# Two scatter sums instead of one, and pad rows dropped, in a mixture-of-experts encoder

## The chip, the cores and the metric

The kernel runs on one core of a Trainium2 chip. The metric is the device time of one execution in microseconds; lower is better.

## What is computed

A bidirectional encoder of two layers over 512 tokens of width 1024, in float32. Layer 0 mixes by Fourier transform and grouped attention, layer 1 by spatial gating. Each layer ends with a mixture of 64 experts, of which each token takes 8:

```
def moe_ffn(x, router_w, router_b, w_gate, w_up, w_down, sh_gate, sh_up, sh_down):
    ...
    _, eidx = lax.top_k(jnp.where(emask, sel, -jnp.inf), TOP_K)
    ...
    def expert_block(args):
        toks, rw, e = args
        xb = x_pad[toks]
        hb = jax.nn.silu(xb @ w_gate[e]) * (xb @ w_up[e])
        return (hb @ w_down[e]) * rw[:, None].astype(xb.dtype)
    ...
    routed = jax.ops.segment_sum(yb.reshape(P, D), row_tok, num_segments=T + 1)[:T]
    shared = (jax.nn.silu(xt @ sh_gate) * (xt @ sh_up)) @ sh_down
    return (routed + shared).reshape(B, S, D)
```

The residual update around it is x <- LayerNorm(alpha * x + sublayer(x)).

## The kernel before

Each engine runs its own instruction stream, written out by hand; semaphores order the streams. In a layer, the mixer and the router come first. Then a loop over the 64 experts runs in steps of one expert, four steps (a quad) to an iteration.

SP loads the weights of one expert (3 MB) into a ring of four slots; the load of expert n + 4 starts when the second product (`down`) of expert n is done. POOL (GpSimd) gathers the tokens of an expert, up to 96 rows, from the tensor `tokens` in memory into `xperm` (`gather`, three indirect DMAs on L1550), four experts ahead. Rows past the expert's count have an index that is out of bounds, and the gather drops them. VectorE turns the gathered rows (`turn_tokens`, L1305), builds the choice matrices for later experts (`choose`, L1250), and multiplies gate by up (L1322). TensorE runs `gate_up` for expert n, then `down` for expert n - 1; at the start of a quad it also computes the slot table of the next one. ACT and VectorE each scale one half of the result into one of two buffers `ysb` (`half_out`, L965 and L1313).

POOL then adds the result rows into the layer's sum `acc[l]` in memory (`scatter`, L1571), by an indirect DMA that accumulates. POOL's order is: gather of expert n + 4, scatter of expert n, gather of expert n + 5, and so on. The scatter of expert n waits for the scatter of expert n - 2 (same buffer), for both halves of the result, and for the scatter of expert n - 1, because both add into the same rows of the same sum. The helper `by_rows` (L1525 to L1533) reads the expert's count and branches to a scatter of 64, 80 or 96 rows; rows past the count are added into 96 spare rows behind the sum's 512.

After the last scatter POOL signals `acc_ready`; ACT loads the sum into `xperm` in four tiles of 128 tokens (L991), VectorE adds tile 0 to the residual `xres` (L1157), POOL adds tiles 1 to 3 (L1594), and VectorE normalises tile by tile (L1109 to L1123). At the start of the program POOL writes zeros into the sums (L1603); ACT waits for these before it loads the first router (L1025).

Of the kernel before, what the change touches and what calls it, by code (L numbers as in the profile page):

```python
# [8 lines left out]
F32 = mybir.dt.float32  # L9
# [3 lines left out]
ALU = mybir.AluOpType  # L13
# [4 lines left out]
P = 128  # L18
D = 1024
T = 512  # L20
NT = T // P
# [11 lines left out]
E = 64  # L33
# [9 lines left out]
DEPTH = 2  # L43


NB = 96
QUADS = E // 4
ROW_STEPS = (NB, 80, 64)
# [23 lines left out]
def build(nc, t, out):  # L72

    with ExitStack() as ctx:
# [8 lines left out]
        xres = sb("xres", [P, NT, D])  # L83
        xperm = sb("xperm", [P, NT, D])
# [17 lines left out]
        work = sb("work", [P, 13000])  # L102
        zeros = work[:, 12864:12864 + P]

        def carve(*sizes):
# [15 lines left out]
        _, qkv_w, rot_w, qkT_w, aT_w, fw_w, gain_w, sm_w, tmp_w = carve(  # L121
            96, NT * QKV_WIDTH, NT * 640, 5 * T, 4 * T, 1024, 128, 96, 1280)
# [58 lines left out]

        xg = xperm[:].rearrange("p t d -> p (t d)")[:, 0:4 * 8 * NB].rearrange("p (b k c) -> p b k c", b=4, c=256)
        of_xg, of_rows = xperm[:, 0, :], xperm[:, 1, :]
        xT_w = xT[:].rearrange("p j t -> p (j t)")
        sh_down = xT_w[:, 0:2048].rearrange("p (c d) -> p c d", c=FC)
        xgT = xgT_w.rearrange("p (b j s) -> p b j s", b=2, j=NK)
# [13 lines left out]


        xs = [nc.dram_tensor(f"tokens{l}", [T, D], F32).ap() for l in range(DEPTH)]
        acc = [nc.dram_tensor(f"sum{l}", [T + NB, D], F32).ap() for l in range(DEPTH)]


        def rings(item, lo, hi):
# [212 lines left out]
        def overflow_pool(pool, l):  # L419

            landed = pool.alloc_register(f"of_landed{l}")
            pool.reg_mov(landed, 0)

            def body(s, e, q):
                pool.reg_add(landed, landed, 16)
                dma_count = pool.snap(landed)
                pool.wait_ge(s["of_ix"], q * 4 + 4)
                pool.sem_inc(pool_tick, 1)
                pool.indirect_dma_start(out=of_xg[0:NB, :], out_offset=None, in_=xs[l],
                                        in_offset=bass.IndirectOffsetOnAxis(ap=of_idx[0:NB, :], axis=0),  # L430
                                        bounds_check=T - 1, oob_is_err=False).then_inc(s["of_gat_dma"], 16)
                pool.wait_ge(s["of_gat_dma"], dma_count)
                pool.sem_inc(s["of_gat"], 1)
                pool.wait_ge(s["of_y"], q + 1)
                pool.sem_inc(pool_tick, 1)
                pool.indirect_dma_start(out=acc[l], out_offset=bass.IndirectOffsetOnAxis(ap=of_idx[0:NB, :], axis=0),
                                        in_=ysb[0:NB, 0, :], in_offset=None, bounds_check=T + NB - 1, oob_is_err=True,
                                        compute_op=ALU.add).then_inc(s["of_sc_dma"], 16)
                pool.wait_ge(s["of_sc_dma"], dma_count)
                pool.sem_inc(s["of_sc"], 1)  # L440

            overflow(pool, l, [("of_gat", 1), ("of_sc", 1)], body)
# [3 lines left out]
        def _(sp):  # L446
# [75 lines left out]
                load_owin(n)  # L522
            overflow_sp(sp, 0)
            sp.sem_inc(counts_read, 1)
            sp.wait_ge(acc_in[NT - 1], 16)
            load_owin(3)
            sp.wait_ge(v_mm, NT)
            load_wout(IT_OWOUT, "o_w_out", 0)
# [377 lines left out]
        def _(act):  # L906
# [38 lines left out]
            def moe(l):  # L945
                norm_and_turn(2 * l + 1)
                act.wait_ge(ln_done, (2 * l + 2) * NT)
                load_norm(2 if l == 0 else 5)
                act.wait_ge(lg_mm, l + 1)
                nc.scalar.activation(scores, ps[:, 0, 0:NT * E].rearrange("p (t e) -> p t e", t=NT), ACT.Sigmoid)\  # L950
                    .then_inc(sg_done, 1)
                for c in range(FC):
                    act.wait_ge(shg_mm, 4 * l + c + 1)
                    nc.scalar.activation(sh_sil[:, c, :], ps[:, 1 + c, :], ACT.Silu).then_inc(sh_silu, 1)

                act.wait_ge(shg_mm, 4 * (l + 1))
                act.dma_start(sh_down, t["sh_w_down"][l].rearrange("(p c) d -> p c d", c=FC)).then_inc(sh_down_in, 16)
                base = l * E

                def half_out(m, b, first):  # L960

                    act.wait_ge(down_mm, m + (base + 1))
                    if not first:
                        act.wait_ge(scattered[b], (m - b) * 8 + 16 * (l * E // 2))
                    nc.scalar.activation(ysb[0:NB, b, 512:1024], ps[0:NB, 5, :], ACT.Copy,  # L965
                                         scale=w_slot[0:NB, bass.ds(m, 1)]).then_inc(y_act, 1)

                def expert_step(n, u, first):
                    b = u % 2
                    act.wait_ge(g_mm, n + (base + 1))  # L970
                    if not (first and u < 2):
                        act.wait_ge(h_done, n + (base - 1))
                    nc.scalar.activation(sil[:, b, :], ps[:, 2, 0:FC * NB], ACT.Silu).then_inc(silu_done, 1)  # L973
                    if not (first and u == 0):
                        half_out(n - 1, 1 - b, first and u < 3)

                def quad(q, first):
                    act.wait_ge(idx_done, q + (l * QUADS + 1))
                    for u in range(SLOTS):
                        expert_step(q * SLOTS + u, u, first)  # L980

                quad(0, True)
                with act.Fori(1, QUADS - 1) as q:
                    quad(q, False)
                quad(QUADS - 1, False)
                half_out(E - 1, 1, False)
                overflow_act(act, l)

                act.wait_ge(acc_ready, l + 1)
                for tt in range(NT):  # L990
                    act.dma_start(xperm[:, tt, :], acc[l][tt * P:(tt + 1) * P, :]).then_inc(acc_in[tt], 16)  # L991

            norm_and_turn(0)
            act.wait_ge(ln_done, NT)
# [30 lines left out]
                act.dma_start(router, t["router_w"][l].rearrange("(p j) e -> p j e", j=NK)).then_inc(router_in, 16)  # L1025
                act.dma_start(rb_w, t["router_b"][l].partition_broadcast(P)).then_inc(router_in, 16)

            act.wait_ge(acc_out, 16 * DEPTH * (NT + 1))
            load_router(0)


# [69 lines left out]
        def _(dve):  # L1101
# [50 lines left out]
            def sum_ready(l):  # L1152

                def tile(tt):
                    if tt == 0:
                        dve.wait_ge(acc_in[0], 16 * (l + 1))
                        nc.vector.tensor_tensor(xres[:, 0, :], xres[:, 0, :], xperm[:, 0, :], ALU.add).then_inc(first_sum, 1)  # L1157
                        dve.wait_ge(first_sum, l + 1)
                    else:
                        dve.wait_ge(acc_sum, l * (NT - 1) + tt)  # L1160
                return tile

            def bc(ap, shape):
# [347 lines left out]
        def _(pool):  # L1511
            step = Steps(pool, pool_step)

            def moe(l):
# [45 lines left out]
                def scatter(n, u, first):  # L1560
                    b = u % 2
                    if not (first and u < 2):
                        pool.wait_ge(scattered[b], (n - b) * 8 + 16 * (l * E // 2))
                    pool.tensor_copy(idx_cur[0:NB, u:u + 1], idx_tab[0:NB, bass.ds(n, 1)]).then_inc(row_cp, 1)
                    pool.wait_ge(row_cp, n + (base + 1))
                    pool.wait_ge(y_dve, n + (base + 1))
                    pool.wait_ge(y_act, n + (base + 1))
                    if not (first and u == 0):
                        pool.wait_ge(scattered[1 - b], (n - u) * 8 + (16 * ((u + 1) // 2) + 16 * (l * E // 2)))
                    pool.sem_inc(pool_tick, 1)  # L1570
                    by_rows(n, ROW_STEPS, ROW_STEPS[1:], lambda rows: pool.indirect_dma_start(  # L1571
                        out=acc[l], out_offset=bass.IndirectOffsetOnAxis(ap=idx_cur[0:rows, u:u + 1], axis=0),
                        in_=ysb[0:rows, b, :], in_offset=None, bounds_check=T + NB - 1, oob_is_err=True,
                        compute_op=ALU.add).then_inc(scattered[b], 16))

                for u in range(SLOTS):
                    gather(u, u, True, 0)
# [12 lines left out]
                pool.sem_inc(acc_ready, 1)  # L1590
                pool.wait_ge(sh_y, 2 * NT * (l + 1))
                for tt in range(1, NT):
                    pool.wait_ge(acc_in[tt], 16 * (l + 1))
                    pool.tensor_tensor(xres[:, tt, :], xres[:, tt, :], xperm[:, tt, :], ALU.add).then_inc(acc_sum, 1)  # L1594


            pool.memset(zeros, 0.0).then_inc(zero_set, 1)
# [2 lines left out]
            for l in range(DEPTH):  # L1600
                for lo in range(0, T + NB, P):
                    hi = min(lo + P, T + NB)
                    pool.dma_start(acc[l][lo:hi, :].rearrange("p (a c) -> p a c", a=8),  # L1603
                                   zeros[0:hi - lo, :].unsqueeze(1).to_broadcast([hi - lo, 8, P])).then_inc(acc_out, 16)
            pool.dma_start(bconsts[:], t["bconsts"]).then_inc(bconst_in, 16)
            pool.dma_start(tok_all[:], t["tok_all"]).then_inc(bconst_in, 16)
            pool.wait_ge(acc_out, 16 * DEPTH * (NT + 1))
            moe(0)
            moe(1)

# [66 lines left out]
```

## Time and profile before

| what | value |
|---|---|
| median of 3 runs | 1889.8 us (1880.75 to 1891.06) |
| the profiled execution | 1889.03 us |
| its span | 1887.1 us |
| TensorE matmul busy | 1753.0 us, 93% of the span |
| VectorE, ACT, POOL busy | 630.7, 245.8, 667.9 us |
| mean granted TensorE clock | 0.967 |

The profiled execution lies within the runs. Its span is the time between its first and last instruction, about 2 us less than its own time. The engine names are PE (TensorE), PEld (its weight loads), DVE (VectorE), ACT (ScalarE), POOL (GpSimd) and SP (SyncE). A busy share is a mean over stages with different limits, so the stage has to be looked at to know what a change there is worth.

### The profile page before, as it was taken

How to read it: one execution, taken by the hardware profiler on the slowest of the kernel's cores; microseconds unless marked ns; L12 is line 12 of the kernel's file. 1: busy time of each engine (PE TensorE's matmuls, PEld its weight loads, DVE VectorE, ACT ScalarE, POOL GpSimd, SP SyncE). 2: the span in 40 equal slices, each digit the busy share in tenths (PEclk: the TensorE clock that was granted, in tenths of full speed). 3: DMA queues.
4: the chain of work that ended last, by engine and by line, in shares of the span. 5: the costliest groups of instructions: out<-in, count | busy, mean ns of one | idle time of the engine just before them, and what ended most of it. 6: DMA issues, size and time to landing. Idle time of an engine off the chain costs nothing.

```text
span 1887.1 us, 49501 instructions
## 1 busy us (share of the span) xinstructions
PE 1753.0 (93%) x19916; PEld 1188.1 (63%) x19917; DVE 630.7 (33%) x1320; ACT 245.8 (13%) x457; POOL 667.9 (35%) x800
## 2 busy tenths in 40 slices
PE   6999998999999999999939999899999999999991
PEld 4576556667767667677614455666777767677770
DVE  4634353322332223222142244433223222233214
ACT  0045120101111011011102112000011101110110
POOL 0200004445554555544320000444455544545532
PEclk9999999999999999999969999999999999999996
DMA  7440045999999999999941224389999999999983
GB/s 286 112 161 1 22 179 198 328 353 371 386 382 383 351 378 369 369 378 381 346 143 67 89 101 186 142 320 345 365 388 374 384 366 379 365 389 388 373 273 106
DMA packets 102808, 532.14 MB, mean 282 GB/s; under 512 B 19484, under 2 KB 21276, under 8 KB 52816
## 3 DMA queue, kind: packets, MB, share of 16 engines
q1 hardware_dynamic: 65808, 435.58, 57.7%
q0 software_dynamic: 31568, 81.34, 17.1%
q10 hardware_dynamic: 5360, 14.20, 2.1%
q8 instruction: 52, 0.85, 0.2%
q14 instruction: 20, 0.16, 0.0%
HBM read 492.15 MB, written 49.61 MB: 287 GB/s over the span
## 4 chain that ended last, share of the span: by engine, by line
DMA 41%; PE 41%; issue 9%; POOLq 4%; DVE 2%; POOL 1%; ACTq 0%; ACT 0%; DVEq 0%; SPq 0%
PE ps L542 39%; DMA sum<-work 38%; POOLq L1525 3%; DMA xperm<-tokens,work 3%; PE ps L802 1%; PE ps L557 1%; POOL xperm L1550 1%; DVE xres L1120 1%; POOLq L1531 1%; DMA lnp<-in_ln_in_b 0%; DVE work L1109 0%; DVE xres L1123 0%; POOL sum L1571 0%; POOL work L1545 0%; DMA xperm<-sum 0%
## 5 line engine op out<-in xcount | busy, mean ns | idle before, releaser
L542 PEld LDWEIGHTS ps<-work,ring 128*64 128x64 f32 x16384 | 697.2, 141 | 98.4 <-issue 83.4
L542 PE MATMUL ps<-work,ring 128*64 128x96 f32 x16384 | 721.0, 250 | 11.2 <-DVE work L1305 10.0
L542 PE MATMUL ps<-ring,work 128*96 128x512 f32 (+1 forms) x1152 | 526.3, 601 | 6.4 <-DVE work L1313 4.8
L1550 POOL DMA_INDIRECT xperm<-tokens,work x384 | 397.0, 1034 | 198.6 <-POOL work L1545 109.3
L1571 POOL DMA_INDIRECT sum<-work x128 | 188.7, 1474 | 483.5 <-issue 464.5
L542 PEld LDWEIGHTS ps<-ring,work 128*96 128x96 f32 (+1 forms) x1152 | 182.0, 166 | 262.3 <-issue 248.4
L1322 DVE TENSOR_TENSOR work<-work,ps 128x192 f32<-128x192 f32 x128 | 45.3, 354 | 606.0 <-PE ps L542 463.7
L1305 DVE STREAM_TRANSPOSE work<-xperm 128x768 f32<-128x768 f32 x128 | 125.0, 977 | 204.9 <-DMA xperm<-tokens,work 204.9
L965 ACT ACTIVATE work<-ps,work 96x512 f32<-96x512 f32 x128 | 87.5, 684 | 807.8 <-PE ps L542 770.2
L542 PE MATMUL ps<-ring,xT 128*128 128x512 f32 (+1 forms) x384 | 156.2, 565 | 0.3 <-DVE xT L1463 0.3
L1518 POOL DMA_DIRECT2D tokens<-xperm x8 | 4.4, 555 | 395.3 <-ACT xperm L926 395.3
L542 PE MATMUL ps<-xT,ring 128*128 128x512 f32 (+2 forms) x352 | 139.9, 555 | 0.0
L542 PE MATMUL ps<-work 128*96 (+4 forms) x928 | 115.3, 253 | 25.1 <-DVE work L1250 24.9
L1313 DVE TENSOR_SCALAR work<-ps,work 96x512 f32<-96x512 f32 x128 | 94.9, 741 | 103.7 <-PE ps L542 85.9
L542 PEld LDWEIGHTS ps<-ring,xT 128*128 128x128 f32 x384 | 73.3, 193 | 76.2 <-issue 74.1
L542 PEld LDWEIGHTS ps<-work 128*96 128x96 bf16 (+1 forms) x928 | 88.4, 154 | 49.7 <-issue 46.7
L542 PEld LDWEIGHTS ps<-xT,ring 128*128 128x128 f32 x352 | 64.8, 193 | 68.7 <-issue 65.0
L1545 POOL COPY work<-work 128x3 int32 (+1 forms) x128 | 81.3, 635 | 58.3 <-DVE work L1278 58.3
L973 ACT ACTIVATE work<-ps 128x192 f32<-128x192 f32 x128 | 42.4, 331 | 392.1 <-PE ps L542 392.1
L1250 DVE TENSOR_TENSOR work<-work,consts 128x384 bf16<-128x384 f32 x128 | 67.0, 531 | 0.1
L557 PE MATMUL ps<-consts,xres 128*128 128x128 f32 x128 | 20.4, 311 | 47.9 <-DVE xres L1123 47.9
L557 PEld LDWEIGHTS ps<-consts,xres 128*128 128x128 f32 x128 | 18.7, 197 | 53.7 <-DVE xres L1123 33.7
(135 smaller groups left out, 705.9 us busy)
## 6 DMA issues: line engine op xcount, KB each, us to landing
ring<-in_exp_w_gate SPq DMA_DIRECT2D x128, 1024.0 KB
ring<-in_exp_w_up SPq DMA_DIRECT2D x128, 1024.0 KB
ring<-in_exp_w_down SPq DMA_DIRECT2D x128, 1024.0 KB
xperm<-tokens,work POOLq DMA_INDIRECT x384
ring<-in_o_w_in SPq DMA_DIRECT2D x8, 768.0 KB
sum<-work POOLq DMA_DIRECT2D x8, 512.0 KB, 9.7
tokens<-xperm POOLq DMA_DIRECT2D x8, 512.0 KB, 2.9
xperm<-sum ACTq DMA_DIRECT2D x8, 512.0 KB, 5.4
```

The lines of the kernel that those rows point to most:

```text
L542: return nc.tensor.matmul(o, lhsT, rhs, start=first, stop=last)
L557: ins = nc.tensor.transpose(ps[:, 4 + (2 * tt + hf) % 4, k * P:(k + 1) * P], xres[:, tt, j::NK], ident)
L965: nc.scalar.activation(ysb[0:NB, b, 512:1024], ps[0:NB, 5, :], ACT.Copy, scale=w_slot[0:NB, bass.ds(m, 1)]).then_inc(y_act, 1)
L973: nc.scalar.activation(sil[:, b, :], ps[:, 2, 0:FC * NB], ACT.Silu).then_inc(silu_done, 1)
L1250: nc.vector.tensor_tensor(pick[:, b, :, :], bc(rankm[:, :, bass.ds(e, 1)], [P, NT, NB]), bc(iota.unsqueeze(1), [P, NT, NB]), ALU.is_equal) ...
L1305: nc.vector.transpose(xgT[:, b, :, :].rearrange("p j (k s) -> p k j s", s=32), xg[:, u, :, :].rearrange("p k (j f) -> p k j f", f=32)).the ...
L1313: nc.vector.tensor_scalar(ysb[0:NB, b, 0:512], ps[0:NB, 4, :], w_slot[0:NB, bass.ds(m, 1)], None, ALU.mult)\
L1322: nc.vector.tensor_tensor(hT[:, b, :, :], sil[:, b, :].rearrange("p (c s) -> p c s", c=FC), ps[:, 3, 0:FC * NB].rearrange("p (c s) -> p c ...
L1525: count = pool.value_load(cnt_tab[0:1, bass.ds(n, 1)], min_val=0, max_val=T)
L1545: pool.tensor_copy(idx4_cur[:, BLOCKS * u:BLOCKS * (u + 1)], idx4_tab[:, bass.ds(n * BLOCKS, BLOCKS)]).then_inc(idx_cp, 1)
L1550: pool.indirect_dma_start(out=xg[0:rows, u, k, :], out_offset=None, in_=xs[l].rearrange("t (a c) -> (t a) c", a=4), in_offset=bass.Indirec ...
L1571: by_rows(n, ROW_STEPS, ROW_STEPS[1:], lambda rows: pool.indirect_dma_start(out=acc[l], out_offset=bass.IndirectOffsetOnAxis(ap=idx_cur[0: ...
```

## The change

Each layer has two sums in memory. Even experts scatter into the first, odd experts into the second, so the wait for the scatter of expert n - 1 is left out. The scatter always issues 96 rows, without reading the count; an index past the 512 tokens is dropped by the bounds check, as the gather does already. At the end of the layer both sums are loaded (the second into `odd_sum`, a part of `work`) and both are added to the residual. Twice as many zero stores stand at the start. The path for experts with more than 96 tokens adds into the first sum.

```
-        acc = [nc.dram_tensor(f"sum{l}", [T + NB, D], F32).ap() for l in range(DEPTH)]
+        acc = [[nc.dram_tensor(f"sum{l}_{b}", [T + NB, D], F32).ap() for b in range(2)] for l in range(DEPTH)]
...
-            sp.wait_ge(acc_in[NT - 1], 16)
+            sp.wait_ge(acc_in[NT - 1], 32)
...
                 for tt in range(NT):
-                    act.dma_start(xperm[:, tt, :], acc[l][tt * P:(tt + 1) * P, :]).then_inc(acc_in[tt], 16)
+                    for b, dst in ((0, xperm), (1, odd_sum)):
+                        act.dma_start(dst[:, tt, :], acc[l][b][tt * P:(tt + 1) * P, :]).then_inc(acc_in[tt], 16)
...
-                        dve.wait_ge(acc_in[0], 16 * (l + 1))
-                        nc.vector.tensor_tensor(xres[:, 0, :], xres[:, 0, :], xperm[:, 0, :], ALU.add).then_inc(first_sum, 1)
-                        dve.wait_ge(first_sum, l + 1)
+                        dve.wait_ge(acc_in[0], 32 * (l + 1))
+                        for b, src in ((0, xperm), (1, odd_sum)):
+                            nc.vector.tensor_tensor(xres[:, 0, :], xres[:, 0, :], src[:, 0, :], ALU.add).then_inc(first_sum, 1)
+                            dve.wait_ge(first_sum, 2 * l + b + 1)
...
-                    if not (first and u == 0):
-                        pool.wait_ge(scattered[1 - b], (n - u) * 8 + (16 * ((u + 1) // 2) + 16 * (l * E // 2)))
                     pool.sem_inc(pool_tick, 1)
-                    by_rows(n, ROW_STEPS, ROW_STEPS[1:], lambda rows: pool.indirect_dma_start(
-                        out=acc[l], out_offset=bass.IndirectOffsetOnAxis(ap=idx_cur[0:rows, u:u + 1], axis=0),
-                        in_=ysb[0:rows, b, :], in_offset=None, bounds_check=T + NB - 1, oob_is_err=True,
-                        compute_op=ALU.add).then_inc(scattered[b], 16))
+                    pool.indirect_dma_start(
+                        out=acc[l][b], out_offset=bass.IndirectOffsetOnAxis(ap=idx_cur[0:NB, u:u + 1], axis=0),
+                        in_=ysb[0:NB, b, :], in_offset=None, bounds_check=T - 1, oob_is_err=False,
+                        compute_op=ALU.add).then_inc(scattered[b], 16)
...
                 for tt in range(1, NT):
-                    pool.wait_ge(acc_in[tt], 16 * (l + 1))
-                    pool.tensor_tensor(xres[:, tt, :], xres[:, tt, :], xperm[:, tt, :], ALU.add).then_inc(acc_sum, 1)
+                    pool.wait_ge(acc_in[tt], 32 * (l + 1))
+                    for b, src in ((0, xperm), (1, odd_sum)):
+                        pool.tensor_tensor(xres[:, tt, :], xres[:, tt, :], src[:, tt, :], ALU.add).then_inc(acc_sum, 1)
+                        pool.wait_ge(acc_sum, 2 * (l * (NT - 1) + tt - 1) + b + 1)
```

On POOL in the expert loop, from the copy of an even expert's row numbers to the scatter (the last row), the program before has these rows; `scattered0` and `scattered1` count the landed scatters of even and odd experts, `y_act` and `y_dve` the two halves of the result.

```order
L1564 ISA [waits scattered0]
L1564 COPY work<-work 96x1
L1525 ISA [waits scattered1,y_act,row_cp,y_dve]
L1525 TENSOR_LOAD work
L1525 ISA x2
L1531 COMPARE_AND_BRANCH
L1571 DMA sum<-work 608x1024
```

After the change the same place, and what follows it up to the copy for the next gather, reads:

```order
L1567 ISA [waits scattered0]
L1567 COPY work<-work 96x1
L1572 DMA sum_0<-work 608x1024 [waits y_act,row_cp,y_dve]
L1545 REGISTER_ALU
L1548 ISA [waits xgT_done]
L1548 COPY work<-work 128x3
```

The wait for the other parity's scatter is gone, and with it the load of the count and the branches. The scatter waits only for its result and its buffer, and the next gather follows it directly.

On POOL at the end of a layer, where the loaded sums are added to the residual, the changed program has these rows (`acc_in1` to `acc_in3` count the loads of a tile, `xperm` is the first sum, `work` the second):

```order
L1596 TENSOR_TENSOR xres<-xres,xperm 128x1024 [waits acc_in1,sh_y]
L1596 TENSOR_TENSOR xres<-xres,work 128x1024 [waits acc_sum]
L1596 TENSOR_TENSOR xres<-xres,xperm 128x1024 [waits acc_in2,acc_sum]
L1596 TENSOR_TENSOR xres<-xres,work 128x1024 [waits acc_sum]
L1596 TENSOR_TENSOR xres<-xres,xperm 128x1024 [waits acc_in3,acc_sum]
L1596 TENSOR_TENSOR xres<-xres,work 128x1024 [waits acc_sum]
```

Before there were three adds, one a tile. Now each tile has two, and each waits for the one before it.

## Rows read from the trace of the kernel before

**Rows 1.** The page's chain that ended last, shares of the span by line.

```profile
PE ps L542 39%; DMA sum<-work 38%; POOLq L1525 3%; DMA xperm<-tokens,work 3%; PE ps L802 1%; PE ps L557 1%; POOL xperm L1550 1%; DVE xres L1120 1%; POOLq L1531 1%; DMA lnp<-in_ln_in_b 0%; DVE work L1109 0%; DVE xres L1123 0%; POOL sum L1571 0%; POOL work L1545 0%; DMA xperm<-sum 0%
```

**Rows 2.** The chain in order of time, layer 0's loop: start us, us, what.

```profile
520.16 9.16 DMA sum<-work
531.27 7.44 DMA sum<-work
```

**Rows 3.** The scatter's line, 388.5 to 926: duration ns min/median/max, first and last start.

```profile
L1571 POOL DMA_INDIRECT sum<-work x54: 1466/1474/1497, 390.2 to 919.3; - x54
...
DMA to landing us min/median/max: 5.4/8.0/10.2
```

**Rows 4.** TensorE in order of time, layer 0: start us, us, operation.

```profile
523.93 5.51 PE L542 MATMUL ps<-work,ring 128*64 128x96 f32 x128
...
532.97 5.51 PE L542 MATMUL ps<-work,ring 128*64 128x96 f32 x128
...
654.51 5.51 PE L542 MATMUL ps<-work,ring 128*64 128x96 f32 x128
...
664.90 3.28 PE L542 MATMUL ps<-work,ring 128*64 128x96 f32 x74
```

**Rows 5.** Both loops' stretches: us, PE, PEld, DVE, ACT, POOL busy, clock, DMA share, GB/s.

```profile
388.50:926.10 537.60, 524.44 (x7723) 382.00 (x7722) 153.72 (x315) 55.14 (x109) 263.74 (x320) 0.98 1.01 374
1293.00:1832.10 539.10, 525.55 (x7721) 382.96 (x7720) 153.31 (x315) 55.13 (x109) 265.64 (x320) 0.98 1.00 372
```

**Rows 6.** TensorE's waits in 388.5 to 926: us in total, times, longest.

```profile
PE ps L542 <- DVE work L1250: 12.3, 8, 3.8
```

**Rows 7.** VectorE's waits in the same stretch.

```profile
DVE work L1305 <- DMA xperm<-tokens,work: 98.2, 45, 7.6
```

**Rows 8.** POOL and VectorE in order of time, around one scatter.

```profile
520.16 1.49 POOL L1571 DMA_INDIRECT sum<-work  x1 [2.87 <-issue]
...
524.25 0.75 DVE L1313 TENSOR_SCALAR work<-ps,work 96x512 f32<-96x512 f32 x1 [0.27 <-PE ps L542]
...
526.42 0.19 POOL L1564 COPY work<-work 96x1 int32 x1
```

**Rows 9.** The page's traffic to and from memory.

```profile
HBM read 492.15 MB, written 49.61 MB: 287 GB/s over the span
```

**Rows 10.** Two stretches of layer 0's loop, columns as in Rows 5.

```profile
500.00:600.00 100.00, 97.37 (x1425) 70.29 (x1424) 30.34 (x65) 10.15 (x20) 51.12 (x62) 1.00 1.02 384
...
740.00:780.00 40.00, 40.00 (x577) 28.38 (x576) 11.74 (x24) 4.06 (x8) 20.91 (x26) 1.00 1.02 388
```

**Rows 11.** The chain in order of time, last scatter of each layer.

```profile
953.26 5.19 DMA sum<-work
...
1853.61 4.74 DMA sum<-work
```

**Rows 12.** VectorE in order of time, the last result of layer 1.

```profile
1845.80 0.75 DVE L1313 TENSOR_SCALAR work<-ps,work 96x512 f32<-96x512 f32 x1 [3.78 <-PE ps L542]
```

**Rows 13.** All engines in order of time behind layer 0's loop.

```profile
959.66 2.91 ACTq L991 DMA_DIRECT2D xperm<-sum  x4
...
965.07 7.92 POOL L1594 TENSOR_TENSOR xres<-xres,xperm 128x1024 f32<-128x1024 f32 x3 [10.39 <-DMA xperm<-sum]
...
966.58 1.28 ACT L921 ACT_TABLE_LOAD   x1 [20.93 <-issue]
...
968.19 2.60 DVE L1120 SCALAR_TENSOR_TENSOR xres<-xres,work,lnp 128x1024 f32<-128x1024 f32 x1
970.83 3.24 DVE L1123 SCALAR_TENSOR_TENSOR xres<-xres,work,lnp 128x1024 f32<-128x1024 f32 x1
...
976.28 1.27 DVE L1120 SCALAR_TENSOR_TENSOR xres<-xres,work,lnp 128x1024 f32<-128x1024 f32 x1
```

**Rows 14.** POOL's zero stores and ACT's router load in order of time.

```profile
48.69 8.84 POOL L1603 DMA_DIRECT2D sum<-work  x10 [47.70 <-PE ps L542]
...
112.20 0.33 ACTq L1025 DMA_DIRECT2D work<-in_router_w  x1
```

More of the change, by code:

```diff
@@ L183, in build @@
         of_xg, of_rows = xperm[:, 0, :], xperm[:, 1, :]
+        odd_sum = work[:, 72:72 + NT * D].rearrange("p (t d) -> p t d", t=NT)
         xT_w = xT[:].rearrange("p j t -> p (j t)")
@@ L435, in body @@
                 pool.sem_inc(pool_tick, 1)
-                pool.indirect_dma_start(out=acc[l], out_offset=bass.IndirectOffsetOnAxis(ap=of_idx[0:NB, :], axis=0),
+                pool.indirect_dma_start(out=acc[l][0], out_offset=bass.IndirectOffsetOnAxis(ap=of_idx[0:NB, :], axis=0),
                                         in_=ysb[0:NB, 0, :], in_offset=None, bounds_check=T + NB - 1, oob_is_err=True,
@@ L1026, in load_router @@
                 act.dma_start(rb_w, t["router_b"][l].partition_broadcast(P)).then_inc(router_in, 16)
-            act.wait_ge(acc_out, 16 * DEPTH * (NT + 1))
+            act.wait_ge(acc_out, 32 * DEPTH * (NT + 1))
             load_router(0)
@@ L1155, in tile @@
                     if tt == 0:
-                        dve.wait_ge(acc_in[0], 16 * (l + 1))
-                        nc.vector.tensor_tensor(xres[:, 0, :], xres[:, 0, :], xperm[:, 0, :], ALU.add).then_inc(first_sum, 1)
-                        dve.wait_ge(first_sum, l + 1)
+                        dve.wait_ge(acc_in[0], 32 * (l + 1))
+                        for b, src in ((0, xperm), (1, odd_sum)):
+                            nc.vector.tensor_tensor(xres[:, 0, :], xres[:, 0, :], src[:, 0, :], ALU.add).then_inc(first_sum, 1)
+                            dve.wait_ge(first_sum, 2 * l + b + 1)
                     else:
-                        dve.wait_ge(acc_sum, l * (NT - 1) + tt)
+                        dve.wait_ge(acc_sum, 2 * (l * (NT - 1) + tt))
                 return tile
@@ L1602, in _ @@
                     hi = min(lo + P, T + NB)
-                    pool.dma_start(acc[l][lo:hi, :].rearrange("p (a c) -> p a c", a=8),
-                                   zeros[0:hi - lo, :].unsqueeze(1).to_broadcast([hi - lo, 8, P])).then_inc(acc_out, 16)
+                    for b in range(2):
+                        pool.dma_start(acc[l][b][lo:hi, :].rearrange("p (a c) -> p a c", a=8),
+                                       zeros[0:hi - lo, :].unsqueeze(1).to_broadcast([hi - lo, 8, P])).then_inc(acc_out, 16)
             pool.dma_start(bconsts[:], t["bconsts"]).then_inc(bconst_in, 16)
             pool.dma_start(tok_all[:], t["tok_all"]).then_inc(bconst_in, 16)
-            pool.wait_ge(acc_out, 16 * DEPTH * (NT + 1))
+            pool.wait_ge(acc_out, 32 * DEPTH * (NT + 1))
             moe(0)
```

## The prediction, made before the changed kernel ran

> **What bounds the kernel now.** I read the chain that ended last first. It is split almost evenly between TensorE's matmuls and one transfer, the scatter `sum<-work` [rows 1]. That transfer is the scatter of one expert's result rows into the layer's sum, so something in the expert loops strings the scatters together. In order of time the chain there goes from scatter to scatter [rows 2]: one starts at 520.16 us and lands 9.16 us later at 529.32, the next starts at 531.27. So 1.95 us lie between a landing and the next start (POOL wakes, reads the expert's row count and branches), and the scatter itself takes 8.0 us from issue to landing at the median [rows 3]. A string of scatters, each waiting for the one before it, cannot go faster than 8.0 + 1.95 = about 9.9 us an expert; measured, the 54 scatters of the long stretch of layer 0 start from 390.2 to 919.3 us, 529.1 / 53 = 10.0 us apart [rows 3].
>
> The next question is what TensorE could do. Without a wait a step of the loop is 9.04 us (523.93 to 532.97), and a step that ends with the slot table of the next four experts is 10.39 us (654.51 to 664.90) [rows 4]. I take the stretch from expert 8's first matmul to expert 63's, 55 steps with 12 slot tables: 55 x 9.04 + 12 x 1.35 = 513.4 us. The trace has 537.6 us in layer 0 and 539.1 in layer 1 [rows 5], so 24.2 and 25.7 us are lost. In layer 0, 13.2 us of that is an idle TensorE, nearly all of it (12.3) waiting for VectorE's L1250, which builds the choice of the next four experts [rows 6]; the rest goes with the granted clock, 0.98 over the stretch, which falls to its lower level after such a stop. VectorE is late because it stands before its transposes of gathered tokens, 98.2 us in 45 waits [rows 7]. And the gathers are late because POOL, which issues them in order behind a scatter, stands at that scatter: the result of one expert is ready at 524.25 + 0.75 = 525.00, its scatter is issued at 531.27 [rows 2, 8], 6.3 us later, and the next gathers come only behind it.
>
> Third, the transfers. Their engines show a share of 1.00 to 1.01 in these stretches, 374 and 372 GB/s [rows 5]. They are no idle reserve, and they set how much of the loss can come back.
>
> **What the change does, part by part.** (1) *The wait on the other scatter is gone, and so are the count and the branches ahead of the scatter.* Scatter n still waits for scatter n - 2, whose buffer it takes, and for its own result. It then starts right after the result, some 5 to 6 us sooner than at 531.27, and the gathers behind it move by the same. POOL's own work from one scatter to the end of the last copy before the next is 526.42 + 0.19 - 520.16 = 6.5 us [rows 8], under TensorE's 9.33 a step (513.4 / 55), so POOL does not bound. A scatter of 8.0 us is over before the result two steps later needs its buffer, with 18 us between them. The stalls through VectorE should nearly vanish. Bound by TensorE, the loops win 24.2 + 25.7 = 49.9 us.
>
> (2) *Pad rows.* The memory was written with 49.61 MB [rows 9]. Zeros (2 x 608 rows of 4 KB), tokens (1024 rows) and the output (512 rows) are 11.27 MB, which leaves 38.34 MB, 9360 rows, 73.1 a scatter. Of these 8 x 512 / 64 = 64 are real, so 9.1 rows or 0.037 MB an expert are saved. An expert moves 374 x 537.6 / 55 = 3.65 MB now, and 3.61 after. What rate holds? Over 100 us with TensorE 97% busy I read 384 GB/s, and 388 over 40 us with TensorE never idle [rows 10]. At 388 an expert takes 9.31 us, at 384 it takes 9.41, at the present mean of 373 it takes 9.69. The first lies under TensorE's 9.33, the others above it. I take 384, the rate that a long stretch shows: 55 x 9.41 = 517.5 us, a gain of 20.1 + 21.6 = **41.7 us**; the bounds are 49.9 (TensorE alone) and 11.3 (373 GB/s, 532.7 us a stretch).
>
> (3) *The end of a layer's loop.* The scatters trail behind TensorE there. From the first matmul of expert 63 (926.1 and 1832.1 [rows 5]) to the last landing (953.26 + 5.19 = 958.45 and 1853.61 + 4.74 = 1858.35 [rows 11]) are 32.4 and 26.2 us. Two scatters are still queued when the last result stands in layer 1, at 1845.80 + 0.75 = 1846.55, which is 14.4 us after 1832.1 [rows 12]. Now the last one can go at once: 14.4 + about 0.4 to issue it + 4.74 = 19.5 us. The gain is 12.9 + 6.7 = **19.6 us**, if layer 0's last result comes as promptly as layer 1's.
>
> (4) *What follows it grows.* ACT issues eight loads for four. The four took 2.91 us, so 2.9 more, and in layer 0 the table load at 966.58, without which the norm has no square root, stands behind all of ACT's issues [rows 13]; the second add of tile 0 on VectorE lies beside that. POOL's adds go from three in 7.92 us to six in 15.8. While they ran, VectorE's two passes over tile 0 took 2.60 and 3.24 us; the same pass of tile 1 after they had ended took 1.27 [rows 13]. Now tile 1 meets them too, which costs up to 1.33 + 1.97 = 3.3 us. Layer 0: 2.9 + 3.3 = 6.2. In layer 1 nothing else stands behind the loads, but the chain there waits for tile 1's sum, one more add of 2.64, and the slowed passes: 5.9. Together **12 us lost**, with bounds of 8 (only the longer issue and 1.2 for an add, twice) and 18 (all of it plus a wait for one add, twice). The Trainium skill (SBUF — State Buffer, Who interferes with whom) says that a VectorE instruction with two SBUF inputs and a GpSimd instruction that reads SBUF exclude each other for a whole instruction. The rows agree in direction; if each of tile 1's two passes waited out a full add of 2.64, as that rule allows, the cost would be 5.3 in place of 3.3, and the sum 4 us higher.
>
> (5) *At nothing.* Twenty zero stores for ten: POOL issued ten in 8.84 us from 48.69, so twenty end near 66, and the first wait for them is ACT's ahead of its router load at 112.20 [rows 14]. 46 us lie between, in which the last stores can land. Should that cover go, ACT's softmax would start late by the excess. SP's fourth block of the next mixer's weights waits for the last of the eight loads, so for some 3 us more; TensorE uses that block last, behind three others, and if the cover were gone those 3 us would be the price.
>
> The sum: 1889.0 (the profiled execution, within 1 us of the median 1889.8) - 41.7 - 19.6 + 12 = 1839.7, so **1840 us**.
>
> **The rivals.** *The transfers were the bound all along.* For it: a share of 1.00. Then weights come no faster than 373 GB/s, TensorE's stop moves from VectorE to the weights, and only the smaller traffic and the end of the loop count: 1889.0 - 11.3 - 19.6 + 12 = 1870. Against it: no wait of TensorE in the stretch is put down to weights [rows 6], and the rate rose to 388 exactly where TensorE did not stop. The Trainium skill (DMA: Bandwidth & Descriptors, Issuing engines are not separate DMA queues) speaks for this rival: transfers started apart still run on the same 16 DMA engines and interleave, so two scatters at once bring no rate. The share in the rows agrees.
>
> *The gathers stay late.* They are issued as three pieces of about 1 us behind the scatter and share its queue. If only half of the stalls go, the loops win 25: 1889.0 - 25 - 19.6 + 12 = 1856. Against it: the 6.3 us by which the scatter was late exceeds the mean wait of 98.2 / 45 = 2.2 us [rows 7, 8].
>
> *Slower.* Two accumulating scatters in flight, each of which reads and writes the memory, slow the weight stream in the loop. To lose 9.4 us (0.5% of the time, about what a measurement of this kernel can tell from no change) against the 7.6 of parts 3 and 4, the loops must lengthen by 17 us in 110 steps, to 9.94 us an expert, which is 3.61 MB at 363 GB/s. Below that rate the kernel is slower; at 355 it is 10.17 an expert, 42 us longer loops, 1923 us. Against it: scatters run 8 of every 10 us already, beside 384 GB/s; in the forecast they last 8 of 9.4 us and hardly meet. That the change saves nothing of the pads is small: 0.037 MB at 384 GB/s is 0.1 us an expert, 11 us in all.
>
> **How the numbers follow.** Forecast (TensorE or 384 GB/s bounds) 0.60, transfers the bound 0.15, gathers late 0.11: all faster, 0.86. Slower through contention 0.07; within 0.5%, where the transfers bind and the end of the layer costs its upper bound or more, 0.07. The range goes from 1828 (49.9 and 19.6 won, 8 lost) to 1870 (the first rival).
>
> **What would show it.** Right: the chain leaves the scatters and runs along TensorE or transfers in the loops; TensorE's wait for L1250 falls from 12.3 us to under 3; the stretches are 513 to 520 us; scatters start under 2 us after the result; the last landing is 19 to 21 us after expert 63's first matmul; two loads and two adds a tile, POOL's adds 16 us. Wrong: TensorE waits for weights, the rate stays near 373 GB/s, a scatter takes well over 8 us, or the end of a layer grows by more than 18 us in both together.

## The result: 2.5% slower, and the profile after

The changed kernel took 1933.28 us at the median (1930.06 to 1934.7), the kernel before on the same chip 1885.89 (1880.75 to 1891.06): a ratio of 1.0249, 95% interval 1.0211 to 1.0287. The forecast was 1840 us, within 1828 to 1870. It was wrong, and in sign.

The chain that ended last has indeed left the scatters, which held 38% of it before [rows 1]. It now runs along TensorE and a transfer that was no part of it: the load of expert weights, `ring<-in_exp_w_down`. The page's chain of the changed kernel, shares of the span by line:

```profile
PE ps L543 61%; DMA ring<-in_exp_w_down 29%; SPq L496 1%; PE ps L803 1%; PE ps L558 1%; DVE xres L1122 1%; DMA sum<-work 1%; DMA xperm<-tokens,work 1%; DMA lnp<-in_ln_in_b 0%; DVE xres L1125 0%; DVE work L1111 0%; DMA work<-sum 0%; ACTq L993 0%; ACTq L1066 0%; POOL xres L1596 0%
```

The same chain in order of time (start us, us, what): three pieces of layer 0's loop, where matmuls and loads of weights take turns, and the last scatter of each layer.

```profile
493.96 20.63 DMA ring<-in_exp_w_down
...
514.81 9.12 PE ps L543 x136
...
525.00 20.71 DMA ring<-in_exp_w_down
...
964.38 6.49 DMA sum<-work
...
1887.80 5.27 DMA sum<-work
```

The two loops' stretches, from expert 8's first matmul to expert 63's, in the columns of [rows 5]:

```profile
387.50:949.10 561.60, 516.46 (x7723) 374.39 (x7722) 152.45 (x316) 55.69 (x110) 265.71 (x322) 1.00 0.98 356
1312.50:1872.50 560.00, 516.21 (x7723) 374.20 (x7722) 152.20 (x315) 55.02 (x109) 265.26 (x322) 1.00 0.97 355
```

Against [rows 5] TensorE's work shrank, from 524.44 to 516.46 us, as its granted clock rose from 0.98 to 1.00, although it stopped 39 times; the stretch grew all the same, by 24.0 and 20.9 us, and the rate fell from 374 and 372 to 356 and 355 GB/s. TensorE's waits in the first of them show where the rest is. 516.46 + 44.9 = 561.4 us, nearly the whole stretch, and the wait for VectorE's L1250 [rows 6] no longer appears:

```profile
PE ps L543 <- DMA ring<-in_exp_w_down: 44.9, 39, 1.9
```

The scatter's line there (duration ns, first and last start), to be held against [rows 3]: it lands 9.5 us after its issue at the median, where it took 8.0.

```profile
L1572 POOL DMA_INDIRECT sum<-work x55: 1444/1492/1510, 388.2 to 939.4; - x55
...
DMA to landing us min/median/max: 8.9/9.5/10.5
```

One step in order of time, all engines (in brackets what ended the engine's idle time). The result is ready at 502.69 + 0.75 = 503.44 and its scatter goes out at 504.34, 0.9 us later, where it was 6.3 us [rows 8]. The delay is gone, and TensorE's next steps wait for weights instead.

```profile
502.69 0.75 DVE L1316 TENSOR_SCALAR work<-ps,work 96x512 f32<-96x512 f32 x1 [2.07 <-PE ps L543]
...
504.34 1.48 POOL L1572 DMA_INDIRECT sum<-work  x1 [3.24 <-DVE work L1316]
...
514.81 5.51 PE L543 MATMUL ps<-work,ring 128*64 128x96 f32 x128 [1.90 <-DMA ring<-in_exp_w_down]
```

Behind layer 0's loop, all engines in order of time, as in [rows 13]: ACT's issues from the first load of a sum, VectorE's four passes over two tiles, and two of POOL's six adds.

```profile
972.12 0.35 ACTq L993 DMA_DIRECT2D xperm<-sum  x1
...
977.84 4.74 ACTq L1066 DMA_DIRECT2D work<-in_o_b_in  x1
...
981.08 2.33 POOL L1596 TENSOR_TENSOR xres<-xres,xperm 128x1024 f32<-128x1024 f32 x1 [15.27 <-DMA work<-sum]
...
984.54 1.28 ACT L922 ACT_TABLE_LOAD   x1 [21.11 <-issue]
...
986.15 3.17 DVE L1122 SCALAR_TENSOR_TENSOR xres<-xres,work,lnp 128x1024 f32<-128x1024 f32 x1
...
989.36 3.24 DVE L1125 SCALAR_TENSOR_TENSOR xres<-xres,work,lnp 128x1024 f32<-128x1024 f32 x1
...
994.82 1.27 DVE L1122 SCALAR_TENSOR_TENSOR xres<-xres,work,lnp 128x1024 f32<-128x1024 f32 x1
994.89 3.39 POOL L1596 TENSOR_TENSOR xres<-xres,work 128x1024 f32<-128x1024 f32 x1
...
996.12 3.24 DVE L1125 SCALAR_TENSOR_TENSOR xres<-xres,work,lnp 128x1024 f32<-128x1024 f32 x1
```

Cut into pieces, the span grew from 1887.1 to 1929.7 us, by 42.6 (us, layer 0 and layer 1 in one number where a piece occurs twice):

| piece | forecast | measured | from |
|---|---|---|---|
| up to expert 8's first matmul, both layers | 0 | -1.2 | what the others leave |
| expert 8 to expert 63 | -41.7 | +44.9 | 537.60 + 539.10 to 561.60 + 560.00 |
| expert 63's first matmul to ACT's first load | -19.6 | -16.3 | 33.6 + 27.2 to 23.0 + 21.5 |
| from there to layer 1's expert 0, or to the end | +12 | +15.2 | 245.2 + 27.8 to 252.5 + 35.7 |

One number was 87 us off. The question is what made the weights late.

### The profile page after: what moved, and what is told of

The parts are those of the page before. It is cut to its first block, busy times and chain, and to the rows that moved or that the text cites. A ratio compares the mean times of both kernels' runs of the same rounds, so it can differ in the third digit from the quotient of the medians.

```text
span 1929.7 us, 48666 instructions
## 1 busy us (share of the span) xinstructions
PE 1732.0 (90%) x19916; PEld 1170.3 (61%) x19917; DVE 635.0 (33%) x1322; ACT 245.5 (13%) x457; POOL 691.9 (36%) x816
## 3 DMA queue, kind: packets, MB, share of 16 engines
q0 software_dynamic: 35872, 81.57, 16.1%
HBM read 496.35 MB, written 66.58 MB: 292 GB/s over the span
## 4 chain that ended last, share of the span: by engine, by line
PE 63%; DMA 31%; DVE 2%; issue 2%; SPq 1%; ACTq 1%; POOL 0%; ACT 0%; POOLq 0%; DVEq 0%
PE ps L543 61%; DMA ring<-in_exp_w_down 29%; SPq L496 1%; PE ps L803 1%; PE ps L558 1%; DVE xres L1122 1%; DMA sum<-work 1%; DMA xperm<-tokens,work 1%; DMA lnp<-in_ln_in_b 0%; DVE xres L1125 0%; DVE work L1111 0%; DMA work<-sum 0%; ACTq L993 0%; ACTq L1066 0%; POOL xres L1596 0%
## 5 line engine op out<-in xcount | busy, mean ns | idle before, releaser
L543 PEld LDWEIGHTS ps<-work,ring 128*64 128x64 f32 x16384 | 686.8, 139 | 189.1 <-issue 175.3
L543 PE MATMUL ps<-work,ring 128*64 128x96 f32 x16384 | 708.5, 248 | 100.1 <-DMA ring<-in_exp_w_down 88.5
L1553 POOL DMA_INDIRECT xperm<-tokens,work x384 | 390.6, 1017 | 197.5 <-POOL work L1548 108.6
L543 PEld LDWEIGHTS ps<-ring,xT 128*128 128x128 f32 x384 | 73.0, 193 | 75.2 <-issue 73.1
L543 PE MATMUL ps<-work 128*96 (+4 forms) x928 | 107.1, 252 | 0.0
L543 PEld LDWEIGHTS ps<-work 128*96 128x96 bf16 (+1 forms) x928 | 82.2, 155 | 22.7 <-issue 20.1
```

The source lines that it names most:

```text
L543: return nc.tensor.matmul(o, lhsT, rhs, start=first, stop=last)
L1553: pool.indirect_dma_start(out=xg[0:rows, u, k, :], out_offset=None, in_=xs[l].rearrange("t (a c) -> (t a) c", a=4), in_offset=bass.Indirec ...
```

## The experiments

The change has two parts that act on the loops: scatters no longer wait for each other, and each issues all 96 rows, with the pads left to the bounds check, where the kernel before issued 64, 80 or 96 by the expert's count. How many rows that was can be read from the page's bytes written, which count the dropped rows too: 66.58 MB with 96 rows always, 54.59 with the three sizes (two sums both times). The difference of 11.99 MB is 2927 rows of 4 KB, 22.9 for each of 128 scatters; so 73.1 rows were issued where it is now 96, 64 of them real. Three theories: the dropped rows take time on the transfer engines; two accumulating scatters in flight slow the weights (the forecast's rival); the transfers were the bound all along. The line under each edit says what was expected, with theories A and B as named there.

Kernels of one group ran on one chip; the kernel before had medians of 1886 to 1888 us in all groups, so that groups can be compared too. "Stretch" is expert 8 to expert 63 in layer 0 and layer 1.

**Two sums, rows as before.** No wait between scatters, but 64, 80 or 96 rows, and pads written to the spare rows:

```diff
-                    pool.indirect_dma_start(... idx_cur[0:NB, u:u + 1] ... bounds_check=T - 1, oob_is_err=False,
+                    by_rows(n, ROW_STEPS, ROW_STEPS[1:], lambda rows: pool.indirect_dma_start(
+                        ... idx_cur[0:rows, u:u + 1] ... bounds_check=T + NB - 1, oob_is_err=True,
```

> Two sums and no wait on the other scatter, as changed, but the scatter keeps its count, its branches and its 64, 80 or 96 rows, with pad rows added into spare rows, so no scattered row is dropped. Theory A (the dropped rows slow the transfers): the rate in the loops returns to 380 to 388 GB/s and the forecast holds, 1840 to 1855 us. Theory B (scatters that no longer wait for one another, or start at another time against the weights, slow the transfers): 1925 to 1945 us, 355 to 362 GB/s in the loops.

Measured: 1864.93 us, 0.9894 [0.9853, 0.9935]; stretches 521.2 and 529.2. Layer 0's, columns as above:

```profile
389.60:910.80 521.20, 514.20 (x7721) 373.42 (x7720) 152.31 (x315) 55.13 (x109) 268.84 (x322) 1.00 1.02 385
```

Without the wait the kernel gets faster, at 385 GB/s in layer 0 and 380 in layer 1: the rate is the one of theory A, though the time is 10 us above its range. Leaving out the wait is not the harm. Nor do scatters meet much without it. Here is the scatter's line in the same stretch of this run:

```profile
L1572 POOL DMA_INDIRECT sum<-work x55: 1433/1474/1497, 391.4 to 903.8; - x55
...
DMA to landing us min/median/max: 7.8/8.1/10.2
```

The starts are (903.8 - 391.4) / 54 = 9.5 us apart, and a scatter lands after 8.1 at the median. In the changed kernel they are (939.4 - 388.2) / 54 = 10.2 us apart, for 9.5 to the landing.

**One sum, 96 rows with dropped pads.** The kernel before, its wait kept; only the rows are changed:

```diff
-                    by_rows(n, ROW_STEPS, ROW_STEPS[1:], lambda rows: pool.indirect_dma_start(
+                    pool.indirect_dma_start(
-                        ... idx_cur[0:rows, u:u + 1] ... bounds_check=T + NB - 1, oob_is_err=True,
+                        ... idx_cur[0:NB, u:u + 1] ... bounds_check=T - 1, oob_is_err=False,
```

> The kernel before, with one sum and the wait on the other scatter, but every scatter issues 96 rows and the bounds check drops the pads. Theory A: the loops are bound by slowed transfers, 1910 to 1940 us, 355 to 362 GB/s in the loops. Theory B: the rate stays where it was, 372 GB/s or more, and the shorter string of scatters (no count, no branches) gives 1870 to 1890 us.

Measured: 1909.92 us, 1.0126 [1.0084, 1.0168]; stretches 550.7 and 555.7.

```profile
387.80:938.50 550.70, 528.16 (x7723) 384.98 (x7722) 153.87 (x316) 55.10 (x110) 265.38 (x322) 0.98 0.99 362
```

Each scatter here still waits for the one before it, and the loops lose all the same, 29.7 us in both layers, at 362 GB/s in layer 0. Time and rate are at the edge of theory A's. TensorE's waits in this stretch:

```profile
PE ps L542 <- DMA ring<-in_exp_w_down: 11.4, 12, 1.5
PE ps L542 <- DVE work L1250: 11.0, 10, 2.0
```

The landing takes 9.0 us at the median for the 8.0 of [rows 3], so the string of scatters itself is longer, and the old wait for L1250 stays beside a new one for weights. The low rate alone is therefore no proof of slowed weights in this run. But either way it is the rows: beside the count and the branches, which are left out, they are all that differs from the kernel before, and with the first run this leaves them as the harm.

**Two sums, few dropped.** The changed kernel with 64, 80 or 96 rows, pads dropped:

```diff
-                    pool.indirect_dma_start(... idx_cur[0:NB, u:u + 1] ...
+                    by_rows(n, ROW_STEPS, ROW_STEPS[1:], lambda rows: pool.indirect_dma_start(
+                        ... idx_cur[0:rows, u:u + 1] ...
```

> Two sums and no wait on the other scatter, with the count and the branches to 64, 80 or 96 rows, and the few pads left in those rows (9 a scatter on average, for 32 in the changed kernel) dropped. Theory A, with a cost for each dropped row: 9 of 32 of the cost of the drop, so 1860 to 1880 us. Theory B: 1925 to 1945 us.

Measured: 1861.85 us, 0.9882 [0.9839, 0.9925]; stretches 521.4 and 528.5.

```profile
388.90:910.30 521.40, 514.24 (x7721) 373.47 (x7720) 152.25 (x315) 55.03 (x109) 268.94 (x322) 1.00 1.01 383
```

Dropping the 9.1 pads instead of writing them wins nothing that can be measured against the first run: 0.5 us in both stretches. From here to the changed kernel only 22.9 dropped rows a scatter are added, and the stretches grow by 40.2 + 31.5 = 71.7 us.

**Two sums, 96 rows, pads written.** The changed kernel, with the pads let through to the spare rows:

```diff
-                        ... bounds_check=T - 1, oob_is_err=False,
+                        ... bounds_check=T + NB - 1, oob_is_err=True,
```

> Two sums, no wait on the other scatter, always 96 rows, but no row dropped: all pads are added into the spare rows, so 32 rows of 4 KB more move in each scatter than in the changed kernel. Theory A: an expert moves 3.74 MB at 384 GB/s, 9.74 us a step, about 1875 us, faster than the changed kernel although it moves more. Theory B: slower than the changed kernel by the added traffic, 1950 to 1975 us.

Measured: 1914.19 us, 1.0151 [1.0109, 1.0193]; stretches 548.5 and 553.4.

```profile
388.20:936.70 548.50, 517.70 (x7723) 375.83 (x7722) 152.33 (x316) 55.57 (x110) 265.01 (x322) 1.00 1.02 377
```

Writing 32 pads a scatter is 19 us *faster* than dropping them, and neither theory had 1914 us. The packets of POOL's queue (queue, packets, MB, share of 16 engines' span) say why the forecast could not see it. The changed kernel's:

```profile
q0 software_dynamic: 35872, 81.57, 16.1%
```

That of two sums with few dropped:

```profile
q0 software_dynamic: 32944, 81.55, 16.7%
```

That of two sums with 96 rows and pads written:

```profile
q0 software_dynamic: 35872, 98.32, 20.6%
```

In engine time (share x span x 16) these are 4971, 4970 and 6308 us. The changed kernel has 2928 packets more than the second, but no more bytes and no more recorded time. The page's count of small packets tells what a dropped row leaves; first the changed kernel, then the one with 96 rows and pads written:

```profile
DMA packets 108262, 536.54 MB, mean 278 GB/s; under 512 B 23868, under 2 KB 25660, under 8 KB 58272
```

```profile
DMA packets 108262, 553.29 MB, mean 289 GB/s; under 512 B 19772, under 2 KB 21564, under 8 KB 58272
```

The difference is 4096 packets under 512 B, 32 a scatter: a dropped row leaves a small packet with next to no recorded time. The 71.7 us by which the loops are longer are 71.7 x 16 = 1147 us of engine time. In part they can be seen at the weights' queue, in the changed kernel and in that with few dropped:

```profile
q1 hardware_dynamic: 65808, 435.58, 58.2%
```

```profile
q1 hardware_dynamic: 65808, 435.58, 58.4%
```

The same packets took 17969 us for 17380, 589 more. The rest stands in no packet.

**How the price grows with the rows.** Steps of 96 and 80 issue 58.65 MB, 4.06 MB more than three steps, which is 7.7 rows a scatter. Pads dropped, and pads written:

```diff
-ROW_STEPS = (NB, 80, 64)
+ROW_STEPS = (NB, 80)
```

> Two sums, no wait on the other scatter, 80 or 96 rows by the count, the pads dropped: 17 dropped rows a scatter, between the 9 of the run with 64, 80 or 96 rows and the 32 of the changed kernel. If every dropped row costs about the same (71 us for 23 rows, 3.1 us a row), 1862 + 24 = 1886 us, range 1876 to 1892. If the cost hangs on the full 96 rows alone, about 1862 us.

> The same with the pads added into spare rows instead of dropped: 17 written pad rows a scatter. If a written pad row costs 49 us / 23 = 2.1 us, 1865 + 17 = 1882 us, range 1874 to 1888, a little under its pair with dropped rows. If dropping is cheaper than writing, over its pair.

Measured, both within 3 us of what the price by the row gave: dropped 1884.43 us, 0.9987 [0.9973, 1.0], stretches 533.7 and 539.4; written 1879.88 us, 0.997 [0.9955, 0.9986], 531.7 and 535.6. Layer 0's stretch with pads dropped:

```profile
388.40:922.10 533.70, 514.77 (x7721) 373.90 (x7720) 152.31 (x315) 55.04 (x109) 264.07 (x322) 1.00 1.00 374
```

And with pads written:

```profile
389.30:921.00 531.70, 515.14 (x7721) 373.85 (x7720) 151.95 (x315) 55.13 (x109) 264.25 (x322) 1.00 1.02 382
```

Now the price of a row, if the loop's time is that of 16 transfer engines: growth of both stretches / 110 steps / rows x 16.

| | rows added | both stretches | us of one engine a row |
|---|---|---|---|
| dropped, three steps to two | 7.7 | +23.2 | 0.44 |
| dropped, three steps to always 96 | 22.9 | +71.7 | 0.46 |
| written, three steps to two | 7.7 | +16.9 | 0.32 |
| written, three steps to always 96 | 22.9 | +51.5 | 0.33 |

Two step sizes give one price each, so it is paid per row. The runs with two steps keep the count and the branches that the changed kernel leaves out, so these are not what costs. For the written rows the packets agree: always 96 against three steps is 6308 - 0.179 x 1861.7 x 16 = 976 us for 2930 rows, 0.33 us a row.

**The addition left out.** The changed kernel, and the one with few dropped rows, with a plain scatter; the weights, rows and indices stay:

```diff
-                        compute_op=ALU.add).then_inc(scattered[b], 16)
+                        compute_op=ALU.bypass).then_inc(scattered[b], 16)
```

> The changed kernel with the scatter's addition left out: rows are written over what stands there, so the layer's sum is not computed. 96 rows, pads dropped. If a dropped row costs because the scatter accumulates, this is as fast as its pair with 64, 80 or 96 rows, within 10 us. If any dropped row of an indirect transfer costs, it is slower than its pair by 50 us or more.

> The pair of the run before: the addition left out too, but the scatter issues 64, 80 or 96 rows by the count and drops the few pads left. 1845 to 1865 us by either theory.

Measured: 1837.06 us, 0.9744 [0.9719, 0.977], stretches 513.3 and 514.1, and 1837.4 us, 0.975 [0.9724, 0.9776], 513.4 and 514.1. Layer 0's stretch of the first; TensorE has no idle time left:

```profile
388.00:901.30 513.30, 513.30 (x7721) 373.31 (x7720) 151.95 (x315) 55.02 (x109) 233.87 (x322) 1.00 0.99 389
```

Plain, 32 dropped rows a scatter show no cost over 9. The second run lies 8 us under its forecast of 1845 to 1865, as real rows pay for the addition too. POOL's queue in it:

```profile
q0 software_dynamic: 32928, 81.55, 12.2%
```

For the same bytes that is 3583 us of engine time against 4970 with the addition: 1387 us for 8192 real rows, 0.17 us more a row. As bytes, both are the same 81.55 MB.

How much does TensorE's floor hide in this pair? An estimate: with the addition and few dropped rows the loops took 1049.9 us. The 0.17 us less a real row make 0.17 x 64 x 110 / 16 = 75 us, so, if the transfers set those loops, as the even price by the row suggests, they alone would need about 975 us here, 52 under the 1027.5 of the floor. That hides up to 52 x 16 / (110 x 22.9) = 0.33 us a dropped row. The 0.45 with the addition would have shown, as some 19 us, so a dropped row is cheaper without it; that it is free is not shown. The scatter itself still gets longer: in layer 0's stretch it lands 8.2 us after its issue at the median with 96 rows, and 7.4 us with few dropped.

**One sum, the wait moved.** The kernel before, with count and branches ahead of the wait for the other scatter and not behind it:

```diff
-                    if not (first and u == 0):
-                        pool.wait_ge(scattered[1 - b], ...)
-                    pool.sem_inc(pool_tick, 1)
-                    by_rows(n, ROW_STEPS, ROW_STEPS[1:], lambda rows: pool.indirect_dma_start(...))
+                    def add_rows(rows):
+                        if not (first and u == 0):
+                            pool.wait_ge(scattered[1 - b], ...)
+                        pool.sem_inc(pool_tick, 1)
+                        pool.indirect_dma_start(...)
+                    by_rows(n, ROW_STEPS, ROW_STEPS[1:], add_rows)
```

> The kernel before with one sum, its spare rows and its 64, 80 or 96 rows, but the wait on the other scatter moved behind the count and the branches, to stand right before the scatter in each branch. If the string of scatters was what held the loops, its pitch falls from 9.9 us (8.0 and 1.95 from landing to next start) to about 9.0 (8.0 to 8.4, and 0.7 to 0.9), under the 9.5 us of the transfers: the loops come out as in the run with two sums and spare rows (521 and 529 us) and the end of a layer stays as short as before, so 1887 - 26 - 6 = 1855 us, range 1848 to 1868. If a second sum is needed to take the string apart: 1880 to 1887 us.

Measured: 1849.92 us, 0.9808 [0.9767, 0.9849]; stretches 520.2 and 529.9. Windows of both:

```profile
388.80:909.10 520.30, 514.88 (x7723) 374.04 (x7722) 152.24 (x315) 55.26 (x109) 266.19 (x322) 1.00 1.02 386
1266.70:1796.60 529.90, 515.02 (x7721) 373.74 (x7720) 153.05 (x315) 55.26 (x109) 265.81 (x322) 1.00 1.01 379
```

Two of the last scatters of layer 0's loop, from the chain in order of time:

```profile
912.35 7.63 DMA sum<-work
...
920.84 7.27 DMA sum<-work
```

From a landing (919.98) to the next start (920.84) are now 0.9 us, where [rows 2] had 1.95. That is enough to let the loops run as fast as with two sums, and the end of a layer stays short: its two pieces take 244.2 + 27.9 us, against 252.5 + 35.7 in the changed kernel. It beats both kernels, and came out within its forecast.

**The same with a step of 48 rows.** `ROW_STEPS = (NB, 80, 64, 48)`:

> The same with a fourth size of 48 rows for experts with few tokens: 71.75 rows a scatter on average for 73.1. At 0.32 us of one of 16 transfer engines a written row, 1.4 rows in 110 steps are 3 us: 1852 us if the run before is 1855. If only the larger sizes bind, no difference.

Measured: 1847.65 us, 0.9799 [0.976, 0.9838], the lowest median of the kernels that compute everything. It can't be told apart from the one before: its layer 0 stretch is 1.3 us longer, its layer 1 stretch 2.3 us shorter.

**Two sums, few dropped, the second sum loaded by SP.** Four of the eight loads behind a layer leave ACT:

```diff
+            def load_odd(l):
+                sp.wait_ge(acc_ready, l + 1)
+                for tt in range(NT):
+                    sp.dma_start(odd_sum[:, tt, :], acc[l][1][tt * P:(tt + 1) * P, :]).then_inc(acc_in[tt], 16)
...
-                    for b, dst in ((0, xperm), (1, odd_sum)):
-                        act.dma_start(dst[:, tt, :], acc[l][b]...
+                    act.dma_start(xperm[:, tt, :], acc[l][0]...
```

> Two sums with 64, 80 or 96 rows and the few pads dropped (1862 us), but SP issues the loads of the second sum at the end of a layer instead of ACT. If ACT's four further issues delay the norm's table load in layer 0 by 2.9 us, that much comes back there and little in layer 1: 1857 to 1860 us. If the adds on POOL and VectorE set the end of the layer, 1861 to 1864 us.

Measured: 1860.41 us, 0.9865 [0.9827, 0.9902], against 1861.85 with all on ACT. Layer 0's end went from 252.6 to 249.5 us, but the medians can't be told apart: inconclusive.

## Why the prediction was wrong, step by step

**Step (1), the wait: the mechanism right, its worth half of the bound.** In the step shown the scatter starts 0.9 us after the result, the stalls through VectorE are gone, and the floor of 513.4 us a stretch is where the plain scatter ends up (513.3 to 514.1). With accumulating rows as before, the loops win 26.3 us in both layers (two sums, rows as before: 537.60 + 539.10 to 521.2 + 529.2), not 49.9: in that kernel TensorE waits 21.2 us for weights over the whole span.

**Step (2), the pad rows: the step that failed.** It took 9.1 rows an expert as "saved", priced them by bytes, and took the rate, "I take 384", as given. The rate was a result, not a given. (Its 3.65 MB an expert come out at 3.66, which is 1.5 us in all.) Dropped rows of an accumulating scatter cost 0.45 us of an engine each, more than the 0.33 of a written one, and the change drops 32 an expert in place of the 9.1 written. The saving itself was next to nothing: two sums with the 9.1 pads dropped gained 0.5 us in the loops over the same with pads written, where the prediction counts 11. By these prices: 32 x 0.45 - 9.1 x 0.33 = 11.4 us of engine time an expert, / 16 = 0.71 us, x 110 = 78 us. Measured, from rows as before to the changed kernel, are 561.60 + 560.00 - 521.2 - 529.2 = 71.2. One of these prices comes in part from the changed kernel itself, so this is a tally; the test is the runs with two steps, which the price by the row foretold. So the loops' +44.9 is -26.3 from the wait and +71.2 from the rows. The bytes hid all of it: 374 GB/s before and 384 where nothing stopped TensorE held for 73 rows a scatter, and with 96, of which 32 are dropped, it is 356. Without the rows' price the forecast would still have been missed by about 25 us, as two sums with rows as before (1864.93) show, most of it in the loops: 26.3 won for 41.7.

**Step (3), the end of the loop, nearly held.** The last landings are 964.38 + 6.49 - 949.10 = 21.8 and 20.6 us after expert 63's first matmul, forecast 19 to 21, so layer 0's is just over. The gain was 16.3 of 19.6.

**Step (4), what follows it, held in size and not wholly in its working.** +15.2 us, forecast 12, bounds 8 to 18. ACT's table load stands 12.4 us behind the first load of a sum, not 6.9 [rows 13]. Of those 5.5 us the eight issues explain the smaller part (from 972.12 to 976.41 + 0.70 = 4.99 us, for 2.91 before): one later issue alone, `work<-in_o_b_in`, took 4.74 us, for 0.77 before. The Trainium skill (SBUF — State Buffer, Who interferes with whom) has VectorE's two-input passes and POOL's reads exclude each other; the trace agrees in direction, 3.17 us beside POOL's adds against 1.27 for the same pass at 994.82, which POOL's last add met only 0.07 us after its start. POOL's six adds took from 981.08 to 998.28, 17.2 us, forecast 15.8.

**Step (5), the edits at nothing, held:** up to expert 8 nothing grew.

**The rivals.** "Slower" gave 355 GB/s and 1923 us, and the kernel came out at 355 to 356 and 1933. The price line was right, the mechanism was not: scatters that no longer wait for each other run beside 385 GB/s and hardly meet, and a string of single ones costs the loops 29.7 us if its rows are dropped. A number that is met doesn't prove the story that gave it. "Transfers were the bound all along" missed in its rate of 373 GB/s: with rows as before the loops run at 385 and 380. The transfers do hold them there, by 1050.4 - 2 x 513.4 = 23.6 us over TensorE's floor; the added rows do the rest. The Trainium skill's rule behind that rival (DMA: Bandwidth & Descriptors, Issuing engines are not separate DMA queues), that transfers started apart share the same 16 engines, is what the runs show: work on POOL's queue came out of the weights' rate, 383 to 356 GB/s in layer 0 with 22.9 more dropped rows a scatter. The prediction did not count rows without bytes as such work.

What stays open: why a dropped accumulating row costs more than a written one was not tried. Half of its time is found in no packet, and the longer packets of the weights prove no cause: with the plain scatter they took about as long (60.9% of 1835.5 us x 16, 17885 us), and TensorE waited for none. What a dropped row of a plain scatter costs is not known: by the estimate above it can be anything up to about 0.33 us. At 9.1 pads dropping and writing can't be told apart (1861.85 and 1864.93), where TensorE hides part of either.

## What to carry to other kernels

Where transfers are near their limit, count rows and their kind, not bytes: an accumulating row costs more than a plain one, and a row that the bounds check drops from an accumulating scatter isn't free, so cut the list to its length before the issue. When a serial wait costs too much, first look at what stands behind it that could stand ahead; moving the count and branches won 1.9% here, without the second sum and the work that it brings.

## What the runs showed of the hardware

- A dropped row of an accumulating scatter costs about 0.45 us of one transfer engine, a written one 0.33. In a plain scatter 32 dropped rows showed no cost over 9 (1837.06 against 1837.4 us), with TensorE at its floor; up to 0.33 us a row could be hidden there, by estimate.
- A real row of an accumulating scatter took 0.17 us more of a transfer engine than one of a plain scatter (4970 against 3583 us of engine time for 8192 rows).
- The page's bytes written count dropped rows as written (66.58 MB in the changed kernel and with pads written alike), while POOL's queue moved 81.57 against 98.32 MB.
- The transfer engines' busy share tells no reserve: it was 0.99 in a stretch of 513.30 us and 0.98 in one of 561.60, for the same weights.
